# A hybrid mixer and expert kernel: the last projection block turned in halves, and two expert weights loaded into the residual's place

**Profiler page.** One profiled execution on the slowest core, in us unless ns is written; L12 is line 12 of the kernel. 1 busy time (PEld: TensorE's weight loads), 2 busy tenths in 40 slices (PEclk: granted clock), 3 DMA queues, 4 the chain that ended last, 5 costly groups with the idle time before them and its releaser, 6 DMA issues. The chain is left out here.

```text
span 874.7 us, 12294 instructions
## 1 busy us (share of the span) xinstructions
PE 835.7 (96%) x4949; PEld 550.1 (63%) x4949; DVE 401.1 (46%) x605; ACT 278.4 (32%) x451; POOL 44.5 (5%) x79
## 2 busy tenths in 40 slices
PE   7999999999999999999999999999999999888993
PEld 7999999999999988877443444434444344233331
DVE  6865555557787754556133222322223222221226
ACT  5544444447777743442111111101111011001113
POOL 4000000001322400000000000000000000000000
PEclk8999999999999999999999999999999999999997
DMA  9555555557565488668999999999999999999992
GB/s 256 147 147 145 145 145 144 144 161 195 161 191 160 142 293 337 238 241 308 399 424 421 420 422 419 421 421 421 421 421 421 421 422 421 422 421 422 421 391 111
DMA packets 128815, 266.42 MB, mean 305 GB/s; under 512 B 9618, under 2 KB 93683, under 8 KB 104435
## 3 DMA queue, kind: packets, MB, share of 16 engines
q1 hardware_dynamic: 128594, 265.76, 81.1%
q10 hardware_dynamic: 178, 0.05, 0.0%
HBM read 263.69 MB, written 2.10 MB: 304 GB/s over the span
## 5 line engine op out<-in xcount | busy, mean ns | idle before, releaser
L1741 PE MATMUL ps<-w_slot,x_t 128*64 128x512 f32 x976 | 239.6, 600 | 5.6 <-DMA w_slot<-in_exp_w_up 5.6
L1457 PE MATMUL ps<-xt_hi,w_hi 128*128 128x272 f32 (+1 forms) x640 | 163.7, 290 | 2.2 <-DVE xt_lo L959 2.2
L1458 PE MATMUL ps<-xt_lo,w_hi 128*128 128x272 f32 (+1 forms) x640 | 160.4, 286 | 0.0
L1741 PEld LDWEIGHTS ps<-w_slot,x_t 128*64 128x64 f32 x976 | 75.7, 136 | 123.4 <-issue 122.7
L947 DVE TENSOR_TENSOR w_lo<-raw,w_hi 128x2048 fp32r<-128x2048 f32 x56 | 127.8, 2286 | 41.3 <-ACT w_hi L687 41.2
L1279 DVE SCALAR_TENSOR_TENSOR h_res<-ps,gates,h_res 128x1024 f32<-128x1024 f32 x64 | 81.9, 1283 | 134.7 <-PE ps L1768 134.7
L687 ACT ACTIVATE w_hi<-raw 128x2048 fp32r<-128x2048 f32 x56 | 107.1, 1915 | 91.1 <-DMA raw<-in_w_in 51.4
L1457 PEld LDWEIGHTS ps<-xt_hi,w_hi 128*128 128x128 f32 x640 | 120.9, 189 | 5.7 <-issue 5.3
L1458 PEld LDWEIGHTS ps<-xt_lo,w_hi 128*128 128x128 f32 x640 | 120.8, 189 | 0.3
L1758 PE MATMUL ps<-w_slot,h_f 128*64 128x512 f32 x424 | 97.5, 605 | 5.5 <-DVE h_f L1288 5.2
L1462 PE MATMUL ps<-xt_hi,w_lo 128*128 128x272 f32 (+1 forms) x640 | 87.9, 286 | 0.0
(11 more groups left out here) (260 smaller groups left out, 817.5 us busy)
## 6 DMA issues: line engine op xcount, KB each, us to landing
w_slot<-in_exp_w_gate SPq DMA_DIRECT2D x61, 1024.0 KB, 18.8
w_slot<-in_exp_w_up SPq DMA_DIRECT2D x61, 1024.0 KB, 19.3
w_slot<-in_exp_w_down SPq DMA_DIRECT2D x53, 1024.0 KB, 18.0
raw<-in_w_in SPq DMA_DIRECT2D x40, 1024.0 KB, 5.7
raw<-in_w_out SPq DMA_DIRECT2D x16, 1024.0 KB, 5.0
w_late<-in_exp_w_down SPq DMA_DIRECT2D x6, 1024.0 KB, 20.6
w_slot<-in_exp_w_down SPq DMA_DIRECT2D x8, 512.0 KB, 16.3
w_late<-in_exp_w_up SPq DMA_DIRECT2D x3, 1024.0 KB, 14.7
```

Of the source, the lines that this page charges most:

```text
L1457: eng.matmul(o, w_hi[s][:, k, :], act_hi[:, k, t0:], start=(k == 0), stop=False, skip_group_check=True)
L1458: eng.matmul(o, w_hi[s][:, k, :], act_lo[:, k, t0:], start=False, stop=False, skip_group_check=True)
L1741: ins = eng.matmul(ps[side * C:(side + 1) * C, bank, :], x(2 * j + c), w_slot[slots[side]][:, half, c * F:(c + 1) * F], start=(j + c == 0) ...
```

**Old kernel.**

- median of 3 runs: 877.64 us (876.5 to 878.82)
- the profiled execution, its own time: 876.48 us
- its span in the trace: 874.7 us
- granted TensorE clock, mean: 0.988
- PE busy: 835.7 us (96%)
- DVE busy: 401.1 us (46%)
- bytes moved: 266.42 MB, mean 305 GB/s
- DMA share and rate, 560 to 700 us: 1.01, 421 GB/s
- TensorE's waits for weights, 560 to 850 us: 6.9 + 0.3 us

**Task.**

```python
h = h + jnp.concatenate([lru_out, att_out], axis=-1) @ w_out[l]
h = h + hier_moe(rmsnorm(h, norm2_g[l]), ...)
out = rmsnorm(h, final_norm_g)
return out[:, N_META:]

def hier_moe(x, rg_w, rg_b, re_w, re_b, w_gate, w_up, w_down):
    ...   # top-1 of 4 groups, softmax over the top-2 of its 4 experts
    y = jnp.zeros_like(xt)
    for e in range(N_EXPERTS):                      # 16
        he = jax.nn.silu(xt @ w_gate[e]) * (xt @ w_up[e])
        y = y + gate[:, e:e + 1] * (he @ w_down[e])
    return y.reshape(shape)
```

**Modification.** The diff does four things. (1) The last output block: token tile 0 is turned during tile 1's products, tile 1 is summed, turned and scaled in two halves of 256 columns; part of the sum of squares is formed ahead; one rank product less. (2) Two more single-use slots lie in the place of `h_res`, for loads 12 and 13 (the last two down blocks of unit 0). `h_res` is free once `hn_lo` is written; unit 0's sums start from `hn_hi` instead of `h_res`, and `hn_lo` is added during unit 1. Load order is kept for slots, but loads 12 and 13 are issued behind 16. (3) Unit 1 accumulates in bank 7, its first pair goes ahead of unit 0's turn. (4) Each half of a row is contiguous in `h_part`, in the down weights and the last half loads; the product with the gain is made ahead, for another quarter of the output, and the stores are reordered.

```diff
-ONCE, LATE = 10, 17
+ONCE, LATE = (10, 12, 13), 19
...
-        h_res, _, _ = place("h_res", [P, NT, D], F32)
+        h_res, H_AT, _ = place("h_res", [P, NT, D], F32)
...
+        w_slot += [place("w_late", [P, 2, PW], F32, DONE_AT)[0],
+                   place("w_once", [P, 2, PW], F32, STAGE + 2 * RING_BYTES + SLOT_BYTES)[0],
+                   place("w_resid0", [P, 2, PW], F32, H_AT)[0], place("w_resid1", [P, 2, PW], F32, H_AT + SLOT_BYTES)[0]]
...
-            return h_res[:, t, :].rearrange("p (a b n) -> p a b n", a=2, b=2)[:, :, i, :]
+            return h_res[:, t, i * D // 2:(i + 1) * D // 2].rearrange("p (a n) -> p a n", a=2)
...
# SyncE
-            for n, end, freed in ((7, 9, N_OUT - 2), (9, 11, N_OUT - 1), (11, 15, N_OUT)):
+            for ns, freed in (((7, 8), N_OUT - 2), ((9, 10), N_OUT - 1), ((11, 14, 15, 16), N_OUT)):
                 eng.wait_ge(chunk_done, OUT0 + freed)
-                for m in range(n, end):
-                    load_static(m)
-            for n in range(15, X_AT):
+                for n in ns:
+                    load_static(n)
+            eng.wait_ge(hn_lo_ready, NT * BLOCKS)
+            eng.wait_ge(members, 1)
+            for n in (12, 13):
+                load_static(n)
+            for n in range(17, X_AT):
                 load_static(n)
...
-                    eng.dma_start(w_slot[slot_of[n]][:, :, b * F:(b + 1) * F],
-                                  wd_rows[B, f, :, :].rearrange("p (a d) -> p a d", a=2)[:, :, b * F:(b + 1) * F])\
+                    eng.dma_start(w_slot[slot_of[n]][:, b, :], wd_rows[B, f, :, b * D // 2:(b + 1) * D // 2])\
...
# ScalarE, the end
-            eng.wait_ge(y_rstd, 2)
-            eng.wait_ge(y_mean, 3)
-            eng.activation(yout[:, 1, 0:D // 2], yout[:, 1, 0:D // 2], ACT.Copy, scale=stat[:, YRS + 1:YRS + 2])\
-               .then_inc(scaled, 1)
+            eng.wait_ge(y_rstd, 1)
+            eng.wait_ge(by_gain, 1)
+            eng.activation(yout[:, 0, 0:D // 2], yout[:, 0, 0:D // 2], ACT.Copy, scale=stat[:, YRS:YRS + 1]).then_inc(scaled, 1)
...
# VectorE, last output block
+            turned_scaled(last, 0)
+            eng.wait_ge(chunk_done, OUT0 + N_OUT)
+            for i in range(2):
+                c0 = last * BLOCK + i * BLOCK // 2
+                h = h_res[:, 1, c0:c0 + BLOCK // 2]
+                ins = eng.tensor_tensor(h, ps[:, OUT_BANKS[last % 2][1], i * BLOCK // 2:(i + 1) * BLOCK // 2], h, ALU.add)
+                ins.then_inc(h_half, 1)
+            eng.wait_ge(h_half, 2)
+            eng.sem_inc(h_ready, 1)
+            rest(last, 0)
+            for i in range(2):
+                eng.wait_ge(half_turned, i + 1)
+                eng.tensor_tensor(h_t[:, 1, i * BLOCK // 2:(i + 1) * BLOCK // 2].rearrange("p (i n) -> p i n", i=2),
...
# VectorE, units
+            def add_first(step):
+
+                t, i = step // 2, step % 2
+                eng.wait_ge(S.combined, step + 1)
+                for a in range(2):
+                    h = h_part(t, i)[:, a, :].rearrange("p (q c) -> p q c", c=KC)
+                    ins = eng.scalar_tensor_tensor(out=h, in0=ps[:, 5 + a, :].rearrange("p (q c) -> p q c", c=KC),
+                                                   scalar=gates[:, t, 0:1], in1=part(hn_hi, t, i)[:, a, :, :].bitcast(F32),
+                                                   op0=ALU.mult, op1=ALU.add)
+                ins.then_inc(S.added, 1)
+
+            def add_rest():
+
+                eng.wait_ge(S.added, 4)
+                for t in range(NT):
+                    h = h_res[:, t, :].rearrange("p (q c) -> p c q", c=KC)
+                    eng.tensor_tensor(h, h, hn_lo[:, t, :, :].bitcast(F32), ALU.add).then_inc(h_whole, 1)
+                eng.wait_ge(h_whole, NT)
...
+                    if k == 1:
+                        eng.wait_ge(S.pair_used, max(ONCE) + 1)
                     for step_n in range(4):
-                        add(S, k - 1, step_n, k - 1, step_n // 2, step_n % 2)
+                        if k == 1:
+                            add_first(step_n)
+                        else:
+                            add(S, k - 1, step_n, k - 1, step_n // 2, step_n % 2)
...
                 if m == 1:
+                    eng.wait_ge(fgain_out, 4)
+                    eng.wait_ge(S.added, 4 * B + 1)
+                    eng.tensor_tensor(yout[:, 0, 0:D // 2], h_res[:, 0, 0:D // 2], fgain[:, 0:D // 2], ALU.mult)\
+                       .then_inc(by_gain, 1)
                     last_rest(1)
...
-            eng.tensor_tensor(yout[:, 1, 0:D // 2], h_res[:, 1, 0:D // 2], fgain[:, 0:D // 2], ALU.mult).then_inc(y_mean, 1)
             root_out(0)
             eng.wait_ge(y_rstd, 1)
-            whole(0, 0)
             whole(0, 1)
             root_out(1)
             eng.wait_ge(y_rstd, 2)
             whole(1, 1)
+            whole(1, 0)
...
# TensorE, units
-                    hidden(S, lambda kc: x_at(g, kc, u), 0, j, (slot_of[n], slot_of[n + 1]))
-                    if k > 0 and j in (2, 3, 5, 6):
-                        combine(S, k - 1, (2, 3, 5, 6).index(j))
+                    hidden(S, lambda kc: x_at(g, kc, u), 7 if k == 1 else 0, j, (slot_of[n], slot_of[n + 1]))
+                    sums_at = (3, 4, 5, 7) if k == 1 else (2, 3, 5, 6)
+                    if k > 0 and j in sums_at:
+                        combine(S, k - 1, sums_at.index(j))
...
+                if k == 0:
+                    pair = first_pair(1)
+                    pair(0)
                 turn(S, k, 2)
                 for n in early[1:]:
                     gather(n)
                 if k == 0:
-                    first_pair(1)
+                    pair(1)
```

More of the change, by code:

```diff
@@ L220, in build @@
         yout = place("yout", [P, NT, D], F32, HN_HI)[0]
+        sq_out = place("sq_out", [P, D // 2], F32, MIX)[0]
         fgain, _, FGAIN_ROW = place("fgain", [P, D], F32, HN_LO)
@@ L299, in build @@
         raw_in = [sem(f"raw_in{i}") for i in range(RING)]
-        slot_in = [sem(f"slot_in{i}") for i in range(SLOTS + 2)]
-        extra_in = [sem(f"extra_in{i}") for i in range(PAIRS // 2)]
+        slot_in = [sem(f"slot_in{i}") for i in range(SLOTS + 1 + len(ONCE))]
+        extra_in = [sem(f"extra_in{i}") for i in range(PAIRS // 4)]
         fgain_in, out_done = sem("fgain_in"), sem("out_done")
@@ L327, in build @@
         h_sq = sem("h_sq")
+        h_whole = sem("h_whole")
+        h_half, half_turned, half_ready = sem("h_half"), sem("half_turned"), sem("half_ready")
         h_ms, h_rstd, rstd_listed = sem("h_ms"), sem("h_rstd"), sem("rstd_listed")
@@ L336, in build @@
         y_sq, y_ms, y_rstd, yout_ready = sem("y_sq"), sem("y_ms"), sem("y_rstd"), sem("yout_ready")
-        fgain_spread, fgain_out, y_half, y_mean, scaled, sqrt_set = (sem("fgain_spread"), sem("fgain_out"), sem("y_half"),
-                                                           sem("y_mean"), sem("scaled"), sem("sqrt_set"))
+        fgain_spread, fgain_out, y_half, y_mean, scaled, sqrt_set, by_gain = (sem("fgain_spread"), sem("fgain_out"), sem("y_half"),
+                                                           sem("y_mean"), sem("scaled"), sem("sqrt_set"), sem("by_gain"))
         def chunk_use(n_slot, phase, i):
@@ L390, in build @@
         for n in range(len(LOADS)):
-            s = SLOTS if n == ONCE else SLOTS + 1 if n == LATE else queue.popleft()
-            if n != ONCE:
+            s = SLOTS + 1 + ONCE.index(n) if n in ONCE else SLOTS if n == LATE else queue.popleft()
+            if n not in ONCE:
                 queue.append(s)
@@ L433, in build @@
         SUMS = {A: (5, 1, 3, 5), B: (1, 3, 5, 1)}
-        TURN_H, LOGITS = (3, 4), (7, 2)
+        TURN_H, TURN_HALF, LOGITS = (3, 4), (4, 5), (7, 2)
         HEADS_FIRST = (2, 3, 0, 1)
@@ L548, in _ @@
                         for j in range(PAIRS):
-                            load_pair(e, j, j, extra_in[j // 2])
+                            load_pair(e, j, j, extra_in[j // 4])
                         eng.wait_ge(X.pair_used, PAIRS * (k - NE + 1))
@@ L570, in _ @@
             eng.wait_ge(yout_ready, 1)
+            store(0, 1)
+            eng.wait_ge(scaled, 1)
             store(0, 0)
-            eng.wait_ge(scaled, 1)
+            eng.wait_ge(yout_ready, 2)
+            store(1, 1)
+            eng.wait_ge(yout_ready, 3)
             store(1, 0)
[L574 to L577, removed]
             eng.wait_ge(out_done, 16 * 2 * NT)
@@ L896, in _ @@
                                 y_high(X, i)
-                hidden_out(S, k, tok[:, g % 2, u, 1:2], g + 1, 0, 2)
+                hidden_out(S, k, tok[:, g % 2, u, 1:2], g + 1, 7 if k == 1 else 0, 2)
                 for n in sum(next_gathers(k), ()):
@@ L911, in _ @@
                 eng.wait_ge(S.added, 4 * B + m + 1)
-                eng.activation(yout[:, t, i * D // 2:(i + 1) * D // 2].rearrange("p (a n) -> p a n", a=2), h_part(t, i),
```

(89 more changed lines are left out.)

4 lines of the change are left out of this document (removed).

**Predicted.** The prediction took weight transfers to set the pace, with one real hole behind the router. It summed 877.6 − 3.7 (slots and earlier TensorE) − 0.8 (tail) − 0.3 (larger pieces) = 872.8 us, range 870.4 to 875.6.

**Effect.** Faster: a run takes 0.52% less time than it did.

The changed kernel takes 872.53 us (median of 4 runs, 872.49 to 873.66) against 877.76 us (4 runs, 876.50 to 878.82) for the kernel before. The ratio is 0.9948, with a 95% interval of 0.9934 to 0.9962: faster by 5.2 us by the medians, by 3.3 to 5.8 us by the interval.

What follows compares the result with a forecast made beforehand.

Steps and rivals of the forecast that it cites:

- That part of the lead would be lost again: From load 29 on, loads wait for the use fifteen before; of 4 us filled behind the router, 3.5 to 4 us together gained.
- a shorter landing: Load 29, released at 441.91 us, lands 8.1 us later against 5.4 us unqueued: 2.7 us of lead can be gained.
- TensorE coming earlier: Before load 29: 0.5 to 0.7 us from the halved last block, up to 0.8 us from the covered list turn.
- the vector work beside it is harmless: Unit 1: the added sums on VectorE, about 4 us, lie beside an engine idle over half the time.
- The fear that unit 1's vector work holds TensorE back by 3 us: Unit 1's later sums and two whole-width additions delay TensorE and later slots; about 880 us; chance of slower 0.03.
- The halved last block: Last output block: 1.02 us of vector work no longer sits before the second residual, gaining 0.5 to 0.7 us.
- The end: Tail: the 1.23 us product with the gain leaves the space between last sum and first root; about 0.8 us net.
- The contiguous half blocks: Last half blocks: larger transfer pieces gain 0 to 0.5 us, entered in the sum as 0.3 us.

**Why the forecast was right in sum and off in its terms.**

The forecast was 872.8 us, faster by 4.8; the measured time is 872.53 us. The sum was right, but three of its terms were not, and their errors cancelled. That part is luck.

**The main cause.** The two additional single-use slots for weights, put where the residual had been, are the largest part of the gain: with the slots left unused and the end of before put back (its order of products and stores) the kernel took 876.20 us, with the slots and this old end 873.92 us, 2.3 us less. With the new end in both (875.43 us without the slots, measured at another time than the changed kernel), the difference is 2.2 to 2.6 us by the ratios to the kernel before. Behind the router no slot was free from 393.1 to 406.8 us, and the queues were busy 0.26 of the time from 404 to 408 us; with two loads of 1 MB issued at 399.0 us they are busy throughout. From 500 to 830 us the queues are busy 1.01 of the time at 421 GB/s in both kernels, so what is moved earlier and is not lost again shortens the kernel.

**That part of the lead would be lost again: right, its size too small.** The forecast said that slots used once give a lead that later releases cut. It set the lead at 3.5 to 4 us where the first load waits again for a slot freed in unit 1 (load 29, counted from the first expert weight as 0), and put 3.7 us into the sum. That load came 3.5 us earlier. But the cut goes on behind it: load 36 came 1.7 us earlier, since the last half of unit 1 releases its slots only 0.67 us sooner than before and the queue has run nearly dry there (330 GB/s from 460 to 464 us instead of 418). The step that failed is that the lead at the first recycled load was taken for the lead that lasts. In all four traces with two slots a lead of 3.4 to 4.7 us at load 29 had shrunk to 1.2 to 2.3 us by load 39, and by the times 2.2 to 2.6 us are left of the 3.7. The lead had to be followed until the queue was deep enough to hide every release. In the trace of before a load lands 8.1 us after its issue at 442 us, still only 8.7 us after it at 466 us, and 11.0 us at 524 us, so the tight releases reach well into unit 2.

**How the 3.5 us at load 29 came about: not as forecast.** The forecast drew 2.7 us from a shorter landing (5.4 instead of 8.1 us), and the rest from TensorE coming earlier. Measured, the landing took 7.2 us, 0.9 us less, and the issue came 2.6 us earlier. Most of the earlier issue has nothing to do with the slots: the kernel without slots and with the old end has 2.3 us of it, because unit 1's first sum now stands behind the pair of products that frees this slot, and there the load lands only 0.4 us earlier, behind a full queue. The 5.4 us were also not those of an empty queue, as the load issued at 407.19 us was still on its way until 415.3 us. The load issued at 406.82 us, when the last one before it was about to land, took 6.0 us.

**One slot instead of two.** With one additional slot half of the hole is filled, and the kernel takes 873.00 us against 872.69 us with two. By the medians the second slot is worth 0.3 us, by the ratios to the kernel before 0.9 us; the runs do not say which. The lead at load 39 is 1.6 us with one slot and 1.2 to 2.3 us with two, so the first one brings most of what lasts.

**That the vector work beside it is harmless: right, though it is larger than said.** The two additions of the residual's low part in unit 1 were put at about 4 us; they take 3.8 us each, 7.5 us in all. Leaving them out gave 873.61 us, no gain, and the lead shrank to the same size by load 39. The fear that unit 1's vector work holds TensorE back by 3 us did not come true either: TensorE waits 0.4 and 0.3 us for two of the first four sums, which now take 2.1 instead of 1.28 us each, and its first down product of unit 1 still starts 0.66 us earlier than before (453.53 instead of 454.19 us).

**The halved last block: wrong, 0.13 us instead of 0.5 to 0.7.** The first expert product starts at 402.95 instead of 403.08 us. The last router products end at about the same time as before (395.65 and 395.75 us), because the token tile that was to be turned in halves waits for VectorE, which first writes the low part of the other tile for 1.04 us. And GpSimd's root, on which the router's sums wait, takes 1.39 us instead of 0.69, so VectorE goes on 0.54 us later. The shorter way from there to the first expert product, with simpler rank products, wins back 0.67 us. The forecast moved the 1.02 us subtraction away from one place and did not ask where it went.

**The end: too small.** The forecast gave 0.8 us, for the vector work alone. That part measures 0.9 us: from the last wait for a down weight to the end of the last product it takes 23.3 us in all three traces with the old end and 22.4 to 22.5 us in all five with the new one. What was not counted is the order of the stores: a store that is ready waited in order behind one that ScalarE had not scaled, and three stores were issued after the last product. From the last product to the end it is 6.1 us before, 5.5 and 6.1 us in the two other kernels with the old end, and 4.9 us in all five with the new one. By traces the new end is worth 1.5 to 2.1 us. The times say less: putting the old end back cost 0.8 us in the kernel without slots and 0.8 to 1.2 us in the changed kernel, and the kernel with the new end but without the low part of the sum took only 0.3 us less than the one with the old end (873.61 and 873.92 us). Such differences are uncertain by a good microsecond, so the exact size stays open.

**The contiguous half blocks (0 to 0.5 us).** The rate rises from 391 to 406 GB/s between 840 and 846 us, but from the last wait for unit A's down weight to the end of the last product it is 23.3 us with them and without, if the old end is kept. They are worth nothing on that stretch.

**The sum.** Slots 2.2 to 2.6, end 0.8 to 2.1, the rest 0.2 to 1.2 us by traces and medians: 5.2 us in all, against a forecast of 3.7, 0.8 and 0.3. What the rest consists of was not separated.

**What to carry to other kernels.**

A buffer that is used only once gives a transfer-bound stage a lead once. What lasted of it here was the smallest lead at a later release, to be followed load by load until the queue is deep, and the first such buffer brought most of it. At the end of a kernel, look at the issues of the stores and not only at the engines: a queue that issues in order lets a ready store wait behind one that is not, which was 0.6 to 1.2 us here by the traces. And when an operation is moved off a path, see on which path it lands.

**What the runs showed of the hardware.**

GpSimd's small operation (128x2, a power of the mean) takes 0.69 us in the kernel before and 1.39 to 1.41 us in all seven traces with the halved block. The timeline of before and of after:

```profile
394.93 0.69 POOL L663 TENSOR_TENSOR stat<-stat 128x2 f32<-128x2 f32 x1 [90.35 <-DVE stat L1188]
394.95 1.02 DVE L1166 TENSOR_TENSOR hn_lo<-h_res,hn_hi 128x512 fp32r<-128x512 f32 x1
```

```profile
394.87 1.01 DVE L1172 TENSOR_TENSOR hn_lo<-h_res,hn_hi 128x512 fp32r<-128x512 f32 x1
395.00 1.39 POOL L670 TENSOR_TENSOR stat<-stat 128x2 f32<-128x2 f32 x1 [90.45 <-DVE stat L1213]
396.43 0.38 DVE L1222 SCALAR_TENSOR_TENSOR rt<-ps,stat,rb 128x20 f32<-128x20 f32 x2 [0.54 <-POOL stat L670]
```

Where GpSimd began 0.02 us before VectorE's subtraction it was quick; where it began 0.13 us after, it ended 0.5 us behind the subtraction's end. The Trainium skill, page "SBUF — State Buffer", section "Who interferes with whom", says that a vector instruction with two SBUF inputs contends with a GpSimd instruction that reads SBUF, and that the order of issue decides who blocks. The traces agree on GpSimd's side. On VectorE's side no blocking shows: the subtraction took 1.02 us where GpSimd was first and 1.01 us where it was second. No run here changed this order alone.

The addition that reads and writes the residual with a stride of 16 elements takes 3.8 us for 128x2048, 1.9 ns an element. A subtraction of the same size without a stride, which splits the weights in the mixer, takes 2.29 us (mean of 56). The Trainium skill, page "VectorE: DVE Perf Modes", section on the TRN2 errata of SBUF-sourced operations, gives 2.29 us for a float32 addition of 2048 elements. The trace agrees for the subtraction without a stride, and the strided addition takes 1.7 times that.

In two of the seven traces with the halved block TensorE's granted clock falls to its lower level, 1.2 GHz, behind the last block, and in the other five it stays at 2.4 GHz. In all seven TensorE had just been idle for 0.90 to 0.92 us at a stretch. In the trace of the kernel before it had been idle for 1.00 us at a stretch, and the clock stayed up. Windows of the kernel without the low part, one of the two:

```profile
393.00:394.00 1.00, 0.65 (x6) 0.41 (x5) 0.86 (x1) 0.87 (x3) 0.00 (x0) 1.00 0.79 172
394.00:395.00 1.00, 0.45 (x4) 0.45 (x5) 1.00 (x5) 0.81 (x1) 0.03 (x1) 1.00 0.86 360
395.00:396.00 1.00, 1.00 (x11) 1.00 (x11) 0.86 (x1) 0.00 (x0) 1.00 (x1) 1.00 1.01 426
396.00:397.00 1.00, 1.00 (x8) 1.00 (x7) 0.56 (x3) 0.00 (x0) 0.37 (x1) 0.56 1.00 418
397.00:398.00 1.00, 1.00 (x6) 1.00 (x6) 0.93 (x4) 0.00 (x0) 0.00 (x0) 0.50 1.01 426
```

The expert stage then starts 0.6 us later (403.52 and, in the other one, 403.61 instead of 402.95 us).
